# Reading PSUM in the order of row pairs when q and k are evicted

**Profile.** One profiled execution on the slowest core, in us unless ns is written; L12 is line 12 of the kernel. 1 busy time (PEld: TensorE's weight loads), 2 busy tenths in 40 slices (PEclk: granted clock), 3 DMA queues, 4 the chain that ended last, 5 costly groups with the idle time before them and its releaser, 6 DMA issues.

```text
span 1376.9 us, 17534 instructions; the slowest of 8 cores (1363.3 to 1376.9 us)
## 1 busy us (share of the span) xinstructions
PE 1078.8 (78%) x6052; PEld 537.0 (39%) x6052; DVE 628.8 (46%) x825; ACT 415.7 (30%) x651; POOL 126.5 (9%) x175
## 2 busy tenths in 40 slices
PE   0065657574791588887199999998999999999999
PEld 0032223131350365665044444443444444444444
DVE  0156675766571366567122222564444444444444
ACT  0245454554303445555122222223112111211120
POOL 2000000000001000001012223244011011000000
PEclk9997768686796555556699999999999999999999
DMA  9911212020038723325910001922532021200113
GB/s 134 189 63 49 74 34 89 31 92 31 1 98 173 147 35 62 63 63 81 197 29 0 0 1 30 216 61 26 97 62 53 9 49 23 53 1 1 62 62 123
DMA packets 49157, 91.70 MB, mean 67 GB/s; under 512 B 5680, under 2 KB 22448, under 8 KB 48432
## 3 DMA queue, kind: packets, MB, share of 16 engines
q0 software_dynamic: 27824, 47.06, 21.4%
q1 hardware_dynamic: 21248, 43.52, 10.1%
HBM read 123.99 MB, written 12.58 MB: 99 GB/s over the span
## 4 chain that ended last, share of the span: by engine, by line
PE 69%; DMA 9%; issue 8%; ACT 6%; DVE 6%; POOL 0%; SPq 0%; DVEq 0%; ACTq 0%; POOLq 0%
PE ps_all L553 16%; PE ps_all L573 16%; PE ps_all L413 5%; PE ps_all L536 4%; PE ps_all L503 4%; PE ps_all L506 4%; PE ps_all L378 4%; PE ps_all L437 3%; PE ps_all L388 3%; DMA arena<-btab 3%; DMA arena<-x 2%; PE ps_all L374 2%; DMA arena<-w_fn 2%; PE ps_all L512 2%; PE ps_all L509 2%
## 5 line engine op out<-in xcount | busy, mean ns | idle before, releaser
L553 PE MATMUL ps_all<-arena 128*128 128x512 bf16 x1024 | 225.2, 381 | 2.5 <-DVE arena L877 1.3
L573 PE MATMUL ps_all<-arena 128*128 128x512 bf16 x1024 | 223.5, 379 | 0.0
L677 ACT ACTIVATE arena<-ps_all 128x512 f32<-128x512 f32 x128 | 76.4, 597 | 345.9 <-PE ps_all L553 344.2
L889 DVE SCALAR_TENSOR_TENSOR arena<-ps_all,arena 128x512 bf16<-128x512 f32 x128 | 88.4, 692 | 137.0 <-ACT arena L677 137.0
L553 PEld LDWEIGHTS ps_all<-arena 128*128 128x128 bf16 x1024 | 100.4, 98 | 125.4 <-issue 6.0
L905 DVE SCALAR_TENSOR_TENSOR arena<-ps_all,arena 128x512 f32<-128x512 f32 x128 | 96.1, 751 | 116.0 <-PE ps_all L573 116.0
L573 PEld LDWEIGHTS ps_all<-arena 128*128 128x128 bf16 x1024 | 100.2, 98 | 120.8
L413 PE MATMUL ps_all<-arena 64*128 64x128 bf16 x640 | 90.2, 304 | 43.3 <-ACT arena L631 41.8
L631 ACT ACTIVATE arena<-ps_all 128x640 bf16<-128x640 f32 x128 | 90.0, 704 | 84.4 <-PE ps_all L413 70.2
L791 DVE TENSOR_TENSOR arena<-arena 128x640 bf16<-128x640 bf16 x128 | 64.4, 512 | 105.5 <-ACT arena L631 103.9
L777 DVE SCALAR_TENSOR_TENSOR arena<-arena 128x512 bf16<-128x512 f32 (+1 forms) x36 | 81.0, 2294 | 55.9 <-ACT arena L617 55.9
(11 more groups left out here) (103 smaller groups left out, 1125.8 us busy)
## 6 DMA issues: line engine op xcount, KB each, us to landing
arena<-x SPq DMA_DIRECT2D x34, 512.0 KB, 3.4
arena<-w POOLq DMA_DIRECT2D x64, 256.0 KB, 9.3
arena<-w_ada POOLq DMA_DIRECT2D x12, 1024.0 KB, 9.2
arena<-w_in POOLq DMA_DIRECT2D x16, 512.0 KB, 22.9
arena<-xT SPq DMA_DIRECT2D x32, 256.0 KB, 17.7
out<-arena SPq DMA_DIRECT2D x32, 256.0 KB, 2.0
fscr<-arena SPq DMA_DIRECT2D x64, 64.0 KB, 2.0
arena<-fscr SPq DMA_DIRECT2D x4, 1024.0 KB, 19.7
```

The costliest lines, as they stand in the source:

```text
L553: ins = e.matmul(bank(f % 4), lhsT=W1q[qt % 2][:, kc, fc * 128:(fc + 1) * 128], rhs=h2T[:, kc, tb * 512:(tb + 1) * 512], start=(kc == 0), ...
L573: ins = e.matmul(bank(4 + n % 4), lhsT=W2q[qt % 2][:, fc, oc * 128:(oc + 1) * 128], rhs=aTq[i % 2][:, fc, :], start=(fc == 0), stop=(fc == 7))
L889: e.scalar_tensor_tensor(out=aTq[i % 2][:, fc, :], in0=bank(f % 4), scalar=0.0, in1=sqf[f % 2], op0=ALU.is_gt, op1=ALU.mult).then_inc(s_aT, 1)
```

**Starting point.**

- time, median of 3: 1377.32 us (1376.59 to 1408.4)
- the profiled execution's own time: 1378.48 us
- its span, slowest core: 1376.9 us
- TensorE busy / VectorE / ScalarE: 1078.8 / 628.8 / 415.7 us
- from 34 to 172 us: TensorE / VectorE / ScalarE busy: 67.51 / 70.34 / 58.66 of 138 us
- from 172 to 340 us: the same: 102.27 / 112.34 / 85.32 of 168 us
- granted TensorE clock in these two stretches: 0.88, 0.73

**Reference program.**

```
h = _rmsnorm(x, norm1_w[l]) * (1.0 + scale1) + shift1
z = h @ w_in[l] + b_in[l]
q, k, v, u, g_a, g_b = jnp.split(z, split_pts, axis=-1)
q = _rmsnorm(q.reshape(b, s, N_NA_HEADS, HEAD_DIM), q_norm_w[l])
k = _rmsnorm(k.reshape(b, s, N_NA_HEADS, HEAD_DIM), k_norm_w[l])
y_na = _neighbourhood_attention(q, k, v, rpb[l]) @ w_na_out[l]
```

**Modification.** The eviction reads PSUM in the order (row pair, column) and writes `zq` without gaps. Squares, sums and `rstd` are then in that order too, so the scaling reads both without gaps and writes 16 runs of 32 tokens (64 bytes); before, it wrote each token's 2 bytes 256 bytes after the last. The block of 256 tokens stays as it was.

```diff
                         if q1 >= 3:
                             e.wait_ge(s_sq, q1 - 2)
                             e.wait_ge(s_qk, q1 - 2)
-                        e.tensor_scalar(out=zq[q1 % 3][:, 0:n], in0=ps[:, 0:n], scalar1=bin_pp[:, bcol:bcol + 1],
+                        z_o, z_i = zq[q1 % 3][:, 0:n], ps[:, 0:n]
+                        if Sx < 8:
+                            z_o = z_o.rearrange("p (r c) -> p r c", r=16)
+                            z_i = z_i.rearrange("p (c r) -> p r c", r=16)
+                        e.tensor_scalar(out=z_o, in0=z_i, scalar1=bin_pp[:, bcol:bcol + 1],
                                         scalar2=None, op0=ALU.add).then_inc(s_proj_ev, 1)
...
                         dst = (qT if isq else kT)[:, idx[1], 0:2048].rearrange(
-                            "p (r c) -> p c r", c=128)[:, Sx * 32:(Sx + 1) * 32, :]
-                        z_v = z_v.rearrange("p (c r) -> p c r", r=16)
-                        r_v = r_v.rearrange("p (c r) -> p c r", r=16)
+                            "p (r c) -> p r c", c=128)[:, :, Sx * 32:(Sx + 1) * 32]
+                        z_v = z_v.rearrange("p (r c) -> p r c", r=16)
+                        r_v = r_v.rearrange("p (r c) -> p r c", r=16)
```

**Predicted.** The prediction took a loop through VectorE's program order in the q and k blocks as the bound: 43 us off for faster scaling, 8 us back for the strided PSUM read, so 1377 - 35 = 1342 us, between 1320 and 1366.

**After the run.** Change in run time: -2.9%.

The changed kernel takes 1337.74 us (median of 4 runs) against 1376.95 us for the kernel before, 39.2 us less; the ratio is 0.9712, with a 95% interval of 0.9687 to 0.9736. The slowest core's span in the profile went from 1376.9 to 1337.9 us.

The account below looks back on a forecast made before the run.

Parts of the forecast that it names:

- a loop through VectorE: In the q and k blocks: eviction, ScalarE's steps, an older tile's scaling, next eviction bound the time; no engine is full.
- 24 turns: In the q and k blocks: evictions hold 7.1% of 306 us, 21.7 us or about 24 turns of the loop.
- 1.8 us less: Scaling of q and k: from 2.52 to 0.7 us with runs of 64 bytes, 43 us in all.
- 8 us were set aside: Eviction's float32 PSUM read 64 bytes apart: 8 us taken as its cost, between nothing and 13 us.
- The sum of 35 us less: Whole kernel: nearly all of the loop's remaining gain arrives at the end, 1377 - 35 = 1342 us.
- the strongest way to no gain: Eviction in the loop: strided PSUM read costs some 2 us above 0.875, kernel 5 us slower, at 1382 us.
- The clock: TensorE in the q and k blocks: granted at 0.73, may move either way, left out of the sum.

**Why the prediction was right.**

**The cause.** The gain is the scaling of q and k, which wrote 2-byte values 256 bytes apart and took 2.52 us for 512 tokens; in runs of 32 tokens it takes 0.75. It stands in a loop of waits that turns 24 times, and each turn became 1.60 us shorter: 38.4 of the 39.2 us. With that half of the change alone the kernel took 1337.52 us, as with the whole change (1337.74); with the eviction's half alone it took 1378.58 us, as before (1379.21 in the same rounds). Either half alone leaves q and k in a wrong token order, with the same sizes and instructions.

**That it counts was read rightly.** The forecast saw a loop through VectorE in blocks where no engine is full. VectorE was busy for 32 of the 52 us of a block of q and k, so it looked free. But each eviction stands in VectorE's order behind the scaling of an older tile, and that scaling waits for a logarithm and an exponential on ScalarE, which stand behind the square of the latest eviction. The chain of waits showed this as "issue" of 1.73 us between the exponential and the next eviction. Nothing but the order in the program ties that eviction to that scaling: the eviction's own wait on `s_qk`, at `q1 - 2`, is for one scaling earlier, so its buffer is already free. Putting the eviction ahead of the scaling may be another way at the same wait; it was not tried. The proof is a run in which the fast scaling was done twice, once into a spare buffer: VectorE was busy for only 26.12 of 46.04 us, and each turn still became 0.66 us longer, and the kernel about 12 us.

**The number of turns held.** The forecast counted 24 turns, by the evictions' share of the chain. A block of q and k became 9.79 us shorter (52.07 to 42.28), which is six turns of 1.6, and there are four such blocks. A block has eight tiles of q and k, but in VectorE's order the first two evictions have no scaling ahead of them, and the last two scalings stand behind the last eviction.

**Two terms were mis-sized, and offset each other.** A turn was put at 1.8 us less, the difference of the scaling's durations. It measured 1.6: the eviction started before the recorded end of the scaling, so what counts is from start to start (2.10 to 0.67 us), and 0.17 us came from the eviction, which took 0.91 us behind the scattered writes and takes 0.74 now. 24 x 1.6 is 38 us, not 43. Against that, 8 us were set aside for the eviction's strided read of PSUM, and it costs nothing: 746 ns at a stride of 64 bytes, and 746 ns without gaps in the kernel with the scaling's half alone. The sum of 35 us less became 39.2. That 1342 us came so near to 1337.74 is thus in part luck: one term was 5 us too large, the other took off 8 us that were not there. For the same reason the strongest way to no gain, a read of PSUM that costs more than the scattered writes, did not come about.

**The clock was not the cause.** TensorE's granted clock, as a share of 2.4 GHz a mean between its two levels of 1.2 and 2.4, was 0.73 in the block before and 0.86 after. With the scaling done twice, which adds work to VectorE alone, it was 0.83: here VectorE's work made the block longer and the clock fell with it, not the other way. And the turns became shorter by what VectorE's two instructions gave back, 1.60 us, which leaves nothing in them for the clock to explain.

**Where a little went.** On the slowest core of each kernel (core 1 before, core 3 after) the attention's first score matmul starts 42.2 us earlier (418.4 to 376.2 us), and the end comes 39.0 us earlier; core by core that matmul starts 39.6 to 43.0 us earlier. The wait before the gate matmuls, for a load of weights, grew from 27.1 to 29.3 us. Cores of one run differ more than this in that part of the kernel (948 to 958 us from that matmul to the end, before), so that these 3 us are not shown to be an effect of the change.

**Beside the Trainium skill.** The Trainium skill's page "Advanced Engine Details and Errata", section "Memory Cachelines", says that SBUF has lines of 16 bytes and that a pattern which goes to a different line at each access pays a penalty. The trace agrees: the scaling took 2.52 us with its writes scattered, and 1.11 us with its writes in runs and both inputs read at a stride of 64 bytes, against 0.75 us without either. Of PSUM the same section of the Trainium skill says that any pattern with gaps slows matmuls significantly; for VectorE's float32 read of PSUM this case shows no such price.

**What to carry to other kernels.**

When a layout has to be turned on the way from PSUM to SBUF in bf16, let a float32 read of PSUM do the turning and write in runs; here a scattered bf16 write of 512 values cost 1.77 us more than one in runs of 32, and the strided read of PSUM nothing. An engine that is 60% busy can still set the time: look for an instruction that stands in program order between two halves of a loop through other engines, and price it from start to start, times the turns that the chain shows. The attention's copy into `attT` still scatters, at 2.3 us a piece; that the scattering is what costs it this was not shown, and what it would give to turn it was not tried.

**What was not expected of the hardware.**

Here a read of float32 at a stride of 64 bytes cost nothing from PSUM (one operand, 746 ns for 512 values either way), but it did from SBUF (two operands, 1106 ns against 750); which of the two, the memory or the second operand, makes the difference was not separated. And an instruction behind scattered writes pays for them too: in the kernel before, the 24 evictions behind a scattering scaling took 0.89 to 0.91 us and the eight with none ahead of them 0.75; in the changed kernel all 32 take 0.74 or 0.75.
